# Low halves of weights on GpSimd at the stage ends, with the first layer's residual and the odd norm's variance rearranged, in a three-layer model block

## The diff under test

`BY_POOL` grows from the chunks 1, 3 to 13 and 52 to 63 by 14 to 18, 51, 64 to 68 and 101 to 116, so GpSimd makes the low halves of the chunks at the stage ends and of the odd head. GpSimd squares the centred v between these chunks, in the order of the odd head, and VectorE sums a tile's squares after it has centred the next tile. In the first layer VectorE multiplies each half of a tile by the gain as soon as its square is taken (`scale`, into four buffers instead of two), and one pass then multiplies by the deviation and adds x (`residual`). The buffers of the squares move.

```diff
-BY_POOL = {1} | set(range(3, 14)) | set(range(52, 64))
+BY_POOL = {1} | set(range(3, 19)) | set(range(51, 69)) | set(range(101, 117))
...
-        tmp_m = [R("tmp_m", [128, 1024]) for _ in range(2)]
+        tmp_m = [R("tmp_m", [128, 1024]) for _ in range(4)]
...
-        tmp_f = [at("tmp_f", TMP + 4096 * j, [128, 1024]) for j in range(2)]
-        junk_f = at("junk_f", TMP + 8192, [128, 512])
+        tmp_f = [at("tmp_f", TMP + 4096 * j if j < 3 else ROWS + 4096, [128, 1024]) for j in range(4)]
+        junk_f = at("junk_f", XRES + 32768, [128, 8, 512])
...
-            def scaled(tag):
-                return lambda i: [res.dve.at(tag, "scaled", i)]
-
-            run(tok([13, 14], False, hH, hL, mixed, [0, 1, 2, 3], scaled("m")))
+            def scaled(tag, h):
+                return lambda i: [res.dve.at(tag, "scaled", i, h)]
...
-            square_f = square("f", junk_f[:, :], lambda: [ffn.pool.at("lo", 38)])
+            square_f = square("f", junk_f[:, 0:4, 384:512], lambda: [prod.at(38, 1)])
...
-            def residual(tag, i, tmp, free):
-                o = tmp[i % 2]
+            def scale(tag, i, h, tmp, free):
+
+                hs = slice(512 * h, 512 * h + 512)
+                w.wait_ge(*res.act.at(tag, "sq", i, h))
+                w.wait_ge(*D["row"].at(tag))
+                for p in free:
+                    w.wait_ge(*p)
+                e.tensor_tensor(tmp[i][:, hs], ps[4 * h + i][:, :], rows[0][:, hs], ALU.mult).then_inc(*res.dve.one(tag, "scaled", i, h))
+
+            def residual(tag, i, tmp):
                 w.wait_ge(*res.dve.at(tag, "rs", i))
-                w.wait_ge(*D["row"].at(tag))
+                w.wait_ge(*res.dve.at(tag, "scaled", i, 1))
                 if tag == "m":
                     w.wait_ge(*D["x_again"].at())
-                for p in free if i < 2 else [res.dve.at(tag, "x", i - 2)]:
-                    w.wait_ge(*p)
-                for h in range(2):
-                    hs = slice(512 * h, 512 * h + 512)
-                    e.scalar_tensor_tensor(o[:, hs], ps[4 * h + i][:, :], st[:, 32 + i:33 + i], rows[0][:, hs],
-                                           ALU.mult, ALU.mult).then_inc(*(res.dve.one(tag, "scaled", i) if h else res.dve.one()))
-                w.wait_ge(*res.dve.at(tag, "scaled", i))
-                e.tensor_tensor(x[:, i, :], x[:, i, :], o[:, :], ALU.add).then_inc(*res.dve.one(tag, "x", i))
+                e.scalar_tensor_tensor(x[:, i, :], tmp[i][:, :], st[:, 32 + i:33 + i], x[:, i, :], ALU.mult, ALU.add).then_inc(*res.dve.one(tag, "x", i))
...
                 if i == 3:
                     turn("xn", 1)
+                scale("m", i, 1, tmp_m, mixer_end())
                 total("m", i)
                 if i:
                     xn_scale(i - 1)
-                residual("m", i, tmp_m, mixer_end())
+                residual("m", i, tmp_m)
                 if i:
                     xn_write(i - 1)
 
-            run(tok_side([13, 14], False, split, lambda i: None))
+            run(tok_side([13, 14], False, split, lambda i: scale("m", i, 0, tmp_m, mixer_end())))
...
+            def a_done():
+                return [ffn.pool.at("lo", 38), ffn.act.at("hi", 38), res.dve.at("xn", 3)]
+
             def f_end(i):
+                scale("f", i, 1, tmp_f, a_done())
                 total("f", i)
-                residual("f", i, tmp_f, [ffn.pool.at("lo", 38), ffn.act.at("hi", 38)])
+                residual("f", i, tmp_f)
...
-                for i in range(4):
-                    v, mu = h64(v1[:, i, :]), vst[:, i, 0:8]
-                    w.wait_ge(*odd.act.at("v", i))
-                    e.tensor_reduce(mu, v, AXX, ALU.add).then_inc(*odd.dve.one())
-                    w.wait_ge(*odd.dve.now())
-                    e.tensor_scalar(mu, mu, 1.0 / 64, None, ALU.mult).then_inc(*odd.dve.one())
-                    w.wait_ge(*odd.dve.now())
-                    e.tensor_tensor(v, v, bc64(mu), ALU.subtract).then_inc(*odd.dve.one("centred", i))
-                    yield
-                    w.wait_ge(*odd.pool.at("square", i))
-                    e.tensor_reduce(vst[:, i, 8:16], h64(vsq[:, i, :]), AXX, ALU.add).then_inc(*odd.dve.one("var", i))
-                    yield
+                for i in range(5):
+                    if i < 4:
+                        v, mu = h64(v1[:, i, :]), vst[:, i, 0:8]
+                        w.wait_ge(*odd.act.at("v", i))
+                        e.tensor_reduce(mu, v, AXX, ALU.add).then_inc(*odd.dve.one())
+                        w.wait_ge(*odd.dve.now())
+                        e.tensor_scalar(mu, mu, 1.0 / 64, None, ALU.mult).then_inc(*odd.dve.one())
+                        w.wait_ge(*odd.dve.now())
+                        e.tensor_tensor(v, v, bc64(mu), ALU.subtract).then_inc(*odd.dve.one("centred", i))
+                        yield
+                    if i:
+                        w.wait_ge(*odd.pool.at("square", i - 1))
+                        e.tensor_reduce(vst[:, i - 1, 8:16], h64(vsq[:, i - 1, :]), AXX, ALU.add).then_inc(*odd.dve.one("var", i - 1))
+                        yield
...
+            run(tok_side([13, 14], False, split, none))
+            run(tok_side([15, 16], True, split, none))
+            lead_side(C_UP, split, none, none)
...
             walk(EVEN_ORDER, F=dense_even(), I=index(), A=idle("A"))
+            run(tok_side([63, 64], False, split, none))
+            run(tok_side([65, 66], True, split, none))
+            lead_side(C_CONV[0][0], split, none, none)
             lows(C_CONV[0][0], 4)
+            run(tok_side(list(range(95, 101)), True, split, none))
+            split(101)
+            split(102)
             w.wait_ge(*D["sgw"].at())
             e.tensor_tensor(sgw[:, :, :], sgw[:, :, :], U[:, :].unsqueeze(1).broadcast_to([128, 8, 128]), ALU.mult).then_inc(*odd.pool.one("sgw"))
-            for i in range(4):
-                w.wait_ge(*odd.dve.at("centred", i))
-                e.tensor_tensor(vsq[:, i, :], v1[:, i, :], v1[:, i, :], ALU.mult).then_inc(*odd.pool.one("square", i))
+            run(tok_side([101, 102], True, split, none))
+
+            def dense_odd():
+                for c in range(C_GC, 111):
+                    yield from feat_side(c, split, none)
+                yield "done"
+
+            def square_v():
+                for i in range(4):
+                    yield
+                    if i:
+                        yield
+                    w.wait_ge(*odd.dve.at("centred", i))
+                    e.tensor_tensor(vsq[:, i, :], v1[:, i, :], v1[:, i, :], ALU.mult).then_inc(*odd.pool.one("square", i))
+                for _ in range(1 + 8):
+                    yield
+                yield "done"
+
+            walk(ODD_ORDER, F=dense_odd(), V=square_v())
+            run(tok_side([111, 112], False, split, none))
+            run(tok_side([113, 114], True, split, none))
+            lead_side(C_CONV[1][0], split, none, none)
             lows(C_CONV[1][0], 4)
```

More of the change, by code:

```diff
@@ L936, in turn_xn @@
                 turn("xn", i, xn[:, i, :], [res.dve.at("xn", i)])
-            def scaled(tag):
-                return lambda i: [res.dve.at(tag, "scaled", i)]
-            run(tok([13, 14], False, hH, hL, mixed, [0, 1, 2, 3], scaled("m")))
+            def scaled(tag, h):
+                return lambda i: [res.dve.at(tag, "scaled", i, h)]
+            run(tok([13, 14], False, hH, hL, mixed, [0, 1, 2, 3], scaled("m", 0)))
             bias_table()
-            run(tok([15, 16], True, hH, hL, mixed, [4, 5, 6, 7], scaled("m"),
+            run(tok([15, 16], True, hH, hL, mixed, [4, 5, 6, 7], scaled("m", 1),
                     {(3, 0): lambda: turn_xn(0), (3, 1): lambda: turn_xn(1)}))
@@ L968, in ready_a @@
                 return [ffn.pool.at("lo", C_UP + k)]
-            run(tok(list(range(39, 45)), False, aH, aL, ready_a, [0, 1, 2, 3], scaled("f")))
-            run(tok(list(range(45, 51)), True, aH, aL, ready_a, [4, 5, 6, 7], scaled("f"),
+            run(tok(list(range(39, 45)), False, aH, aL, ready_a, [0, 1, 2, 3], scaled("f", 0)))
+            run(tok(list(range(45, 51)), True, aH, aL, ready_a, [4, 5, 6, 7], scaled("f", 1),
                     {(3, 0): two_turns, (3, 1): lambda: turn_res(2)}))
@@ L1479, in on_end @@
                         w.wait_ge(*res.act.now())
-                        e.activation(junk, ps[4 * h + i][:, :], ACT.Square, accum_out=st[:, a:a + 1]).then_inc(*res.act.one(tag, "sq", i, h))
+                        e.activation(junk, q4v(ps[4 * h + i][:, :]), ACT.Square, accum_out=st[:, a:a + 1]).then_inc(*res.act.one(tag, "sq", i, h))
                     return on_end
@@ L1496, in xn_deviation @@
                 e.activation(st[:, 4 + i:5 + i], st[:, i:1 + i], ACT.Sqrt, bias=col("eps6"), scale=1.0 / 1024).then_inc(*res.act.one("xn", "sd", i))
-            square_m = square("m", junk_m[1][:, 0:512], mixer_end)
+            square_m = square("m", q4v(junk_m[1][:, 0:512]), mixer_end)
             def m_end(i):
@@ L2173, in two_turns @@
```

(2 more changed lines are left out.)

## The computation

```python
def rmsnorm(x, w):
    return x * lax.rsqrt(jnp.mean(x * x, axis=-1, keepdims=True) + EPS) * w

def first_block(x, ...):
    h = rmsnorm(x, pre_mix_norm[l])
    proj = h @ w_in[l]
    ...
    mix = jnp.concatenate([att, ssd, gdn], axis=-1) @ w_out[l]
    x = x + rmsnorm(mix, post_mix_norm[l])
    h = rmsnorm(x, pre_ffn_norm[l])
    f = (jax.nn.silu(h @ ffn_w_gate[l]) * (h @ ffn_w_up[l])) @ ffn_w_down[l]
    return x + rmsnorm(f, post_ffn_norm[l])

def odd_mixer(x, w_in, sgu_g, sgu_w, sgu_b, conv_w, w_o):
    h = x @ w_in
    u, v, g_b, g_c, z = _split(h, ODD_WIDTHS)
    u = jax.nn.gelu(u)
    v = layer_norm(jax.nn.gelu(v).reshape(bsz, seq, G_C, HEAD_DIM), sgu_g)
    v = v.reshape(bsz, seq // CHUNK_2, CHUNK_2, G_C, HEAD_DIM)
    mix = jnp.einsum('gts,bnsgd->bntgd', jnp.tril(sgu_w), v) + ...
    o_c = u * mix.reshape(bsz, seq, C_WIDTH)
    o_d = g_b * causal_dwconv_2(g_c * z, conv_w)
    return jnp.concatenate([o_c, o_d], axis=-1) @ w_o

def second_block(x, ...):
    for layer in range(2):
        m = even_mixer(...) if layer % 2 == 0 else odd_mixer(...)
        x = layer_norm(ALPHA * x + m, ln_g[layer, 0], ln_b[layer, 0])
        f = conv_ffn(x, ffn_w_up[layer], ffn_conv_w[layer], ffn_w_down[layer])
        x = layer_norm(ALPHA * x + f, ln_g[layer, 1], ln_b[layer, 1])
    return x
```

## The kernel as it stood

| | |
|---|---|
| time, median of 3 runs | 1930.08 us (1929.76 to 1931.78) |
| profiled execution: time, span | 1931.88 us, 1930.0 us |
| TensorE busy | 1877.8 us (97% of the span) |
| VectorE, ScalarE, GpSimd busy | 978.8, 731.5, 249.5 us |
| mean granted TensorE clock | 0.987 |
| wL on VectorE, L1781 | x250, mean 1265 ns |
| wL on GpSimd, L2450 | x48, mean 2351 ns |

### One profiled run, no edit

The page is one execution under the profiler, slowest core; times in us unless marked ns, Lnnn a source line. Parts: engine busy times, 40 slices in busy tenths (PEclk is TensorE's granted clock), DMA queues, the critical chain, the costliest instruction groups (busy, mean ns, idle before and its releaser), DMA issues.

```text
span 1930.0 us, 23339 instructions
## 1 busy us (share of the span) xinstructions
PE 1877.8 (97%) x9766; PEld 1548.4 (80%) x9766; DVE 978.8 (51%) x1557; ACT 731.5 (38%) x1229; POOL 249.5 (13%) x168
## 2 busy tenths in 40 slices
PE   7999978999999999999999999999999999999998
PEld 6888967888888888767789888888778888888886
DVE  5676455323222254776566555522664475555334
ACT  6664444323231243556724434421333244434211
POOL 1433500111110023211000111100000001111000
PEclk9999979999999999999999999999999999999999
DMA  5211022132323232101022232232322313222321
GB/s 197 87 37 64 29 89 88 66 109 88 109 88 109 76 132 95 66 23 45 14 78 103 92 108 89 94 135 76 109 88 87 110 66 109 92 105 87 120 98 66
DMA packets 28764, 170.01 MB, mean 88 GB/s; under 512 B 3386, under 2 KB 5602, under 8 KB 10866
## 3 DMA queue, kind: packets, MB, share of 16 engines
q1 hardware_dynamic: 28660, 168.53, 25.4%
HBM read 166.37 MB, written 2.11 MB: 87 GB/s over the span
## 4 chain that ended last, share of the span: by engine, by line
PE 90%; DVE 8%; ACT 1%; issue 1%; DMA 0%; POOL 0%; SPq 0%; DVEq 0%; ACTq 0%
PE ps L570 26%; PE ps L572 26%; PE ps L571 26%; PE ps L1091 2%; DVE wL L1781 1%; PE ps L1019 1%; PE ps L1054 1%; PE ps L1058 1%; PE ps L1076 1%; DVE x L2316 1%; DVE x L2311 1%; DVE hL L1788 1%; PE ps L685 1%; PE ps L650 1%; PE ps L849 0%
## 5 line engine op out<-in xcount | busy, mean ns | idle before, releaser
L570 PE MATMUL ps<-hH,wH 128*128 128x512 f32 (+1 forms) x1568 | 604.2, 385 | 7.8 <-DVE hL L1788 4.8
L571 PE MATMUL ps<-hL,wH 128*128 128x512 f32 (+1 forms) x1568 | 592.0, 378 | 0.0
L572 PE MATMUL ps<-hH,wL 128*128 128x512 f32 (+1 forms) x1568 | 592.0, 378 | 0.0
L1781 DVE TENSOR_TENSOR wL<-raw,wH 128x1024 fp32r<-128x1024 f32 (+2 forms) x250 | 306.2, 1265 | 378.2 <-ACT wH L1260 378.2
L1260 ACT ACTIVATE wH<-raw 128x1024 fp32r<-128x1024 f32 (+2 forms) x298 | 290.5, 1024 | 281.8 <-PE ps L572 281.8
L570 PEld LDWEIGHTS ps<-hH,wH 128*128 128x128 f32 x1568 | 297.2, 190 | 69.1 <-issue 5.9
L572 PEld LDWEIGHTS ps<-hH,wL 128*128 128x128 f32 x1568 | 296.8, 189 | 54.2
L571 PEld LDWEIGHTS ps<-hL,wH 128*128 128x128 f32 x1568 | 297.2, 190 | 52.6 <-issue 1.4
L570 PE MATMUL ps<-wH,aH 128*128 128x512 f32 x528 | 209.0, 396 | 0.0
L571 PE MATMUL ps<-wL,aH 128*128 128x512 f32 x528 | 208.8, 395 | 0.0
L572 PE MATMUL ps<-wH,aL 128*128 128x512 f32 x528 | 208.8, 395 | 0.0
(11 more groups left out here) (370 smaller groups left out, 1907.9 us busy)
## 6 DMA issues: line engine op xcount, KB each, us to landing
raw<-in_wbig SPq DMA_DIRECT2D x139, 1024.0 KB, 4.9
rows<-in_rows SPq DMA_DIRECT2D x12, 512.0 KB, 5.9
x<-in_x SPq DMA_DIRECT2D x8, 512.0 KB, 5.4
raw<-in_wbig SPq DMA_DIRECT2D x8, 512.0 KB, 3.5
out<-x SPq DMA_DIRECT2D x4, 512.0 KB, 2.6
near<-u_scratch SPq DMA_DIRECT2D x1, 1024.0 KB, 6.9
raw<-in_wbig SPq DMA_DIRECT2D x1, 1000.0 KB, 7.5
raw<-in_wbig SPq DMA_DIRECT2D x1, 600.0 KB, 10.2
```

The costliest lines, as they stand in the source:

```text
L570: e.matmul(o, hi, m_hi, start=first, stop=False)
L571: e.matmul(o, hi, m_lo, start=False, stop=False)
L572: return e.matmul(o, lo, m_hi, start=False, stop=end)
L1781: e.tensor_tensor(wL[r][:, cs], raw[r][:, cs], wH[r][:, cs].bitcast(F32), ALU.subtract).then_inc(*low_dve.one(c, h))
```

## Expected

TensorE was taken as the bound, busy 97% of the span, with only idle stretches at stage ends and the slow clock behind them winnable. 7.5 + 4 - 2, less about 1, gave 8.5 us: 1921.5 us, between 1914 and 1929.

## Measured

New time over old: 0.996, so close to no change.

| | before | after |
|---|---|---|
| time, median of 5 runs | 1930.87 us (1929.76 to 1932.38) | 1923.45 us (1922.64 to 1924.32) |
| ratio to before, 95% interval | | 0.996 (0.9947 to 0.9972) |
| profiled execution: time, span | 1931.88, 1930.0 us | 1922.64, 1920.8 us |
| VectorE, GpSimd busy | 978.8, 249.5 us | 926.2, 383.7 us |
| mean granted TensorE clock | 0.987 | 0.992 |

The change is 7.4 us (0.4%) faster. TensorE does the same work (9766 matmuls in both) and is busy with it for 1872.5 us, before for 1877.8; what changed is where it waits, and at which clock it works behind the waits.

A forecast was written before the change was run, and what follows sets the result against it.

The forecast's parts named there:

- about 7.5 us of waits: TensorE's waits at the first mixer's end, two later ends and the odd head: about 7.5 us would go.
- 4 of clock: Behind two of the gaps, where TensorE's clock is 0.57 and 0.50: perhaps 4 us come back with shorter gaps.
- 2 for a collision: At the write of xn tile 2: 2 us taken back, as VectorE stands still with both inputs in SBUF beside GpSimd.
- 1 for smaller ones: Smaller collisions, no place named: about 1 us taken off the sum.
- both waits: At the first mixer's end: TensorE's waits of 1.0 us for xn and 3.0 us for hL should nearly go.
- The 3.62 us for xn of tile 3: At the first mixer's end: the other 3.6 us wait for xn stays, tile 3's square behind tile 2's turn.
- The hL waits at two layer norms' ends: At two later stage ends: TensorE's hL waits of 0.9 and 0.8 us go.
- The odd head was forecast at no change: Gating products' 4.2 us wait for v: nothing won; 9.4 us of subtractions leave VectorE, GpSimd's run beside its last eight passes.
- The way to the other side: At every stage end: GpSimd's subtractions block VectorE longer than its own took, clock drops, 1935 us; slower given 0.09.

## Looking back

### Why the prediction was right in its sum, and which of its steps missed

The forecast was 8.5 us faster, from about 7.5 us of waits and 4 of clock, less 2 for a collision and 1 for smaller ones. Measured were 7.4 us (1930.87 to 1923.45). The sum came out near in part by luck. In the profiled pair the mixer's end gave 5.0 us and the place ahead of the odd head 4.2, two layer norms' ends 1.0 each, and the odd head took 2.0 back, where nothing was forecast; against that loss, and waits that shrank less than forecast, stood a collision priced at 2 us that cost 0.4. The terms, one by one:

**The main cause is the rearranged residual at the end of the first mixer, and not the subtractions taken off VectorE.** The forecast had TensorE wait there for xn (1.0 us) and hL (3.0 us) because VectorE subtracts two low halves first and makes two more passes per tile, and let both causes go together. They were never weighed apart, and that is the step that failed. Nor did both waits nearly go: 1.07 us for hL stayed and 0.43 for the xn of tile 2 came new, so 2.5 us of waits went at that end. With the residuals rearranged alone the kernel took 1925.62 us, 4.4 us less than before, and that end took 16.84 us, as in the whole change (16.83; before 21.8, and 20.8 in the trace of a kernel with the same code at this end). With the low halves moved alone the kernel took 1932.44 us, 2.4 us more than before, and that end took 25.8. Behind the rearranged residuals the same move is a gain, of 2.2 us by the medians (1925.62 to 1923.45) and 2.9 by the ratios to before; so the two parts' gains don't add up. A tile's residual behind its deviation is one pass of 1.3 us instead of passes of 1.4 and 1.2, which counts twice ahead of the xn of tile 1, in the residuals of tiles 1 and 2; so, with the residuals alone, xn of tile 1 begins 2.7 us earlier (317.61 for 320.31, 0.2 of it brought along from ahead of this end), and the subtractions fit in the time so won. Without that, GpSimd's subtractions fall on the add of tile 2 and the xn of tile 1: those took 3.08 and 3.36 us where they had taken 1.23 and 1.28.

**That VectorE's operations stand still beside GpSimd was right, and the size of its first term was wrong.** The forecast took back 2 us for the write of xn tile 2. The pass itself grew as foreseen, from 1.28 to 3.43 us, but it had slack: TensorE waited 0.43 us for it. (The instructions on 8x512 from which the forecast read this, 2.77 us for 0.68, are multiplications and not subtractions; the reading stands.) The Trainium skill, in "SBUF — State Buffer", section "Who interferes with whom", calls the ports that the two engines share an exclusive lock, has a VectorE instruction with two SBUF inputs contend with a GpSimd instruction that reads SBUF, and one with at most one SBUF input, outside VectorE's two-port modes, not contend. The traces agree: both inputs in SBUF, 1.28 us became 3.43; one input in PSUM (hL from ps and hH), two passes took 1.28 us together, beside GpSimd's subtractions from 1378.88 to 1383.85:

```profile
1379.19 1.28 DVE L1788 TENSOR_TENSOR hL<-ps,hH 128x512 fp32r<-128x512 f32 x2
1378.88 4.97 POOL L2458 TENSOR_TENSOR wL<-raw,wH 128x1024 fp32r<-128x1024 f32 x2 [2.60 <-ACT wH L1260]
```

A multiplication by a constant with a single input in SBUF can stand still too: that of v's means took 1.06 us at 1416.50, beside GpSimd, and 0.17 us at 1410.41, without it.

**The clock came back.** About 4 us were expected behind two gaps. At the mixer's end the waits fell from 7.63 us (1.01, 3.00, 3.62) to 5.12 (1.07, 0.43, 3.62), and the end is 4.96 us shorter, which leaves 2.4 us for the clock, 0.57 before and 1.00 now from 324 to 332 us. Ahead of the odd head the waits fell from 2.95 to 1.41 us and the stretch by 4.2, which leaves 2.7, where the clock had been 0.50. Together 5.1 us in the profiled pair. That is an upper figure for the kernels as such, since a second trace of the same code had 1.0 us less to win at the mixer's end; with it taken off, the forecast's 4 us were about right.

**The 3.62 us for xn of tile 3 stayed,** to the hundredth, as forecast: the square of tile 3 stands behind the turn of tile 2 in ScalarE's order, and nothing in the change moves it.

**The hL waits at two layer norms' ends went, but not for nothing.** 0.93 and 0.84 us went, each of those ends is 1.0 us shorter up to its last turn, and behind it TensorE waits 0.41 and 0.50 us for a low half from GpSimd where it had waited 0.27 and 0.26 for one from VectorE.

**The odd head was forecast at no change, and lost 2.0 us.** That was the one place where the forecast saw both a gain (9.4 us of subtractions leave VectorE) and a price (collisions), and let them cancel. With the eight chunks 103 to 110 back on VectorE the kernel took 1920.41 us, 3.0 less than the change by the medians (2.1 by the ratios to before), and this stretch (from the turn of tile 3 to the last wait for v) took 44.8 us, in the change 47.9 and before 45.9. Measured against that kernel, the price has two parts: 0.95 us for the head's first chunk, whose low half comes later because GpSimd takes 2.4 us where VectorE takes 1.3; and 1.9 us in the first wait for v (2.92 for 1.06; before 2.12), since the first product took 2.73 us beside GpSimd and 0.69 without. Of the eight passes that the forecast had collide there, only this first one did. The gain was none, because VectorE waits there for ScalarE's deviation in any case, 2.0 us in the change, and its own subtraction fits into that wait but for 0.2 us. With the subtractions on VectorE in both, the stretch is 1.1 us shorter than before; what is left of the change in it is the rearranged variance, which was not tried alone.

**The way to the other side** that the forecast named, GpSimd's subtractions blocking VectorE at every stage end for longer than VectorE's own took, is real at one end: moved alone they made the kernel 2.4 us slower, through the residual's add and the xn at the mixer's end. At the layer norms' ends it did not come; with the low halves moved alone, too, the first of them was 0.9 us shorter (11.36 us from its first turn to its last, before 12.30). In the whole change the residuals gave the mixer's end room.

What stays open: how the 4.4 us of the rearranged residuals divide between the halves scaled early and the fused last pass was not tried apart. The residuals alone also shortened the stretch ahead of the odd head, from 18.10 to 15.93 us, and in its trace GpSimd's product with the mask no longer falls between VectorE's two subtractions there (2.35 us for 4.53); so the 4.2 us won there in the whole change are not all owed to the moved low halves. Nor do the medians add up to tenths of a microsecond: in the profiled pair the change is 9.2 us, by the medians 7.4.

### What to carry to other kernels

Before moving work off a busy engine's queue, ask what that engine does when the work is gone: in the odd head VectorE made the low halves while it waited anyway, and the move to GpSimd slowed the very passes it was to free. In this kernel, moving elementwise work to GpSimd paid where the VectorE passes beside it read PSUM (hL ahead of the odd head), and cost where they read two SBUF tensors on the critical chain (the add and xn at the mixer's end, the first product of v). Shortening the chain itself (scale before the statistic is known, one fused pass behind it) brought 4.4 us by itself, of the 7.4 of the whole; when two parts of a change reach for the same wait, cost each of them alone.

### What the runs showed of the hardware beyond what was expected

A gap of the same length is not followed by the same loss each time. In the kernel before and in the one where only the low halves of chunks 101 and 102 are moved to GpSimd, the code and the waits at the mixer's end are alike (0.98 and 3.00 us for 1.01 and 3.00), yet the clock from 324 to 328 us was 0.57 in one and 0.83 in the other, and the next turn began at 334.08 and at 333.09 us. The kernel with only chunks 101 and 102 moved (us, busy by engine, granted clock, DMA share, GB/s; before, the clock was 0.57 in both stretches):

```profile
324.00:328.00 4.00, 2.23 (x14) 2.26 (x15) 3.61 (x9) 2.75 (x7) 0.00 (x0) 0.83 0.71 260
328.00:332.00 4.00, 4.00 (x27) 4.00 (x27) 3.97 (x5) 0.70 (x1) 0.00 (x0) 0.74 0.01 2
```

So a gain or a loss of about 1 us behind one gap is within what the clock did from one traced execution to another, and effects of that size are better read at the place than from the total.
